# A two-layer hybrid decoder step: one projection stage with the norm's factor behind the products, and prompt attention with four heads to a step

**Trace summary.** One profiled execution on the slowest core, in us unless ns is written; L12 is line 12 of the kernel. 1 busy time (PEld: TensorE's weight loads), 2 busy tenths in 40 slices (PEclk: granted clock), 3 DMA queues, 4 the chain that ended last, 5 costly groups with the idle time before them and its releaser, 6 DMA issues. The chain is left out here.

```text
span 1311.4 us, 19361 instructions; the slowest of 8 cores (1275.5 to 1311.4 us)
## 1 busy us (share of the span) xinstructions
PE 1076.6 (82%) x7300; PEld 941.8 (72%) x7300; DVE 658.3 (50%) x1498; ACT 539.5 (41%) x1040; POOL 222.2 (17%) x245
## 2 busy tenths in 40 slices
PE   0999699859999997599999095874998987389996
PEld 0999699859898996366666083644776776389996
DVE  3874110214545554589888444552433433356673
ACT  4452110232544455377767152332443433244443
POOL 3441000002111110000000503336542110000000
PEclk9999899989999999699999598867889898699999
DMA  6451212441122010711300548684556530735550
GB/s 151 116 132 65 73 60 86 130 132 48 43 95 97 21 65 5 203 43 41 77 1 4 158 85 235 223 230 144 173 170 215 152 92 9 233 134 162 178 161 34
DMA packets 135558, 146.84 MB, mean 112 GB/s; under 512 B 49738, under 2 KB 110234, under 8 KB 133930
## 3 DMA queue, kind: packets, MB, share of 16 engines
q1 hardware_dynamic: 119274, 93.46, 25.9%
q0 software_dynamic: 11520, 40.93, 9.5%
q10 hardware_dynamic: 4672, 11.22, 2.4%
HBM read 120.49 MB, written 25.09 MB: 111 GB/s over the span
## 5 line engine op out<-in xcount | busy, mean ns | idle before, releaser
L273 PE MATMUL projg_acc<-xh,projg_w_hi 128*128 128x412 f32 (+2 forms) x352 | 123.9, 352 | 11.1 <-POOL projg_w_lo L307 11.1
L274 PE MATMUL projg_acc<-xl,projg_w_hi 128*128 128x412 f32 (+2 forms) x352 | 121.9, 346 | 0.0
L275 PE MATMUL projg_acc<-xh,projg_w_lo 128*128 128x412 f32 (+2 forms) x352 | 121.8, 346 | 0.0
L273 PE MATMUL proj_acc<-xh,proj_w_hi 128*128 128x412 f32 (+2 forms) x256 | 85.4, 334 | 17.1 <-DVE proj_w_lo L307 17.1
L307 POOL TENSOR_TENSOR projg_w_lo<-projg_w_raw,projg_w_hi 128x1024 fp32r<-128x1024 f32 x12 | 37.9, 3159 | 331.8 <-ACT projg_w_hi L303 331.8
L766 PEld LDWEIGHTS pattn_out<-pattn_v,pattn_a 128*128 128x128 f32 x528 | 69.2, 191 | 31.9 <-issue 27.7
L1297 POOL DMA_INDIRECT gdn_kvp<-in_pool,gdn_index x64 | 61.7, 963 | 144.1 <-PE gdn_pout L1413 128.3
L274 PE MATMUL proj_acc<-xl,proj_w_hi 128*128 128x412 f32 (+2 forms) x256 | 85.2, 333 | 0.0
L275 PE MATMUL proj_acc<-xh,proj_w_lo 128*128 128x412 f32 (+2 forms) x256 | 85.1, 333 | 0.0
L237 PE MATMUL rows_acc<-rows_hi,xh 128*128 128x260 f32 x272 | 78.9, 290 | 0.4 <-DVE rows_lo L250 0.4
L273 PE MATMUL finish_acc<-finish_xn_hi,finish_w_hi 128*128 128x272 f32 x256 | 74.4, 291 | 4.9 <-DVE finish_xn_lo L2006 4.9
(11 more groups left out here) (316 smaller groups left out, 2694.4 us busy)
## 6 DMA issues: line engine op xcount, KB each, us to landing
finish_w_raw<-in_w_finish SPq DMA_DIRECT2D x48, 512.0 KB, 4.0
tmp_gdn_kv<-projg_y ACTq DMA_DIRECT2D x8, 1028.0 KB, 5.2
proj_w_raw<-in_w_proj SPq DMA_DIRECT2D x16, 512.0 KB, 6.5
gdn_kv<-tmp_gdn_kv SPq DMA_DIRECT2D x16, 512.0 KB, 5.4
rows_x<-in_x SPq DMA_DIRECT2D x15, 512.0 KB, 4.6
projg_w_raw<-in_w_gdn SPq DMA_DIRECT2D x12, 512.0 KB, 4.0
out_vb<-rows_out SPq DMA_DIRECT2D x16, 260.0 KB, 4.7
out_k<-proj_out SPq DMA_DIRECT2D x4, 1028.0 KB, 5.4
```

What stands on the lines that cost most here:

```text
L273: pe.matmul(out, w_hi(c), x_hi(c), start=(c == 0), stop=False)
L274: pe.matmul(out, w_hi(c), x_lo(c), start=False, stop=False)
L275: mm = pe.matmul(out, w_lo(c), x_hi(c), start=False, stop=(c == KC - 1))
```

**Old kernel.**

| what | value |
|---|---|
| time, median of 3 runs (lowest, highest) | 1310.38 us (1304.18, 1350.17) |
| profiled execution, span of its slowest core | 1311.4 us (cores from 1275.5 us) |
| PE busy, DVE busy, ACT busy, POOL busy | 1076.6, 658.3, 539.5, 222.2 us |
| stage rows, first issue to last store's end | about 0 to 139 us, its products from 34.5 us |
| between the products of rows and of proj | 139 to 147 us |
| stage proj, PE busy in 147 to 287 us | 130.6 us |
| between the products of proj and of projg | 287 to 295.3 us |
| stage projg, products | 295.3 to 511.2 us |
| stage pattn | 531 to 727 us, its products from 538.5 us |
| stages gdn and finish | 727 to 1136, 1136 to 1311 us |

**Reference program.**

```python
def rms_norm(x, w):
    xf = x.astype(jnp.float32)
    y = xf * lax.rsqrt(jnp.mean(xf * xf, axis=-1, keepdims=True) + NORM_EPS)
    return (y * w.astype(jnp.float32)).astype(x.dtype)

def ab_mixer(xn, w_in, ...):                 # layer 0, xn = rms_norm(h, norm_w[0]), D_MODEL = 1024
    proj = jnp.einsum('ntd,dc->ntc', xn, w_in)
    sb_q, sb_k, sb_v, sb_z, g_qkv, g_z, g_b, g_a = jnp.split(proj, splits, axis=-1)
    ...
    o_a = stick_breaking_attention(q, keys, vals, sb_bias, q_offset) * jax.nn.silu(sb_z)   # 8 heads of 64
    qkv = jax.nn.silu(causal_conv(g_qkv, gdn_buf, conv_w))      # 4 taps along the tokens
    gq = l2norm(gq) * (GDN_DK ** -0.5); gk = l2norm(gk)         # 4 heads of 128
    ...

# stick-breaking attention: s < t strictly
# z_ts = q_t.k_s/sqrt(D) + b_h, A[t,s] = sigmoid(z_ts) * prod_{s<j<t} (1 - sigmoid(z_tj)), out_t = sum_s A[t,s] v_s
```

**Change tried.** The first three stages become one, `projections`. x is multiplied by the norm's weight only, and split; the norm's factor, from the sums of squares, is applied when a product leaves PSUM. One list of steps orders the work, and every engine walks through it. Two buffers for weights, two for their split parts and a ring of three output buffers serve it; the convolution follows each group of columns. In `prompt_attention` a step takes four heads: a score is a product over 64 partitions, one head in each half of them, and weighted values are products whose output lies in one half of the partitions. The running sum's row moves from the first partition to the last, and with it the value rows and the constants; it is taken from the last 32 partitions.

The list of steps (new lines; declarations and a few waits are cut):

```diff
+def projection_blocks():
+    k = [(SB_LONG, n) for n in range(SBW // P)]
+    q = [(SB_SHORT, n) for n in range(4, 8)]
+    z = [(SB_SILU, n) for n in range(8, 16)]
+    gq, gk, gv = ([(GDN_LONG if part else GDN_SHORT, 3 * h + part) for h in range(GH)] for part in range(3))
+    return [k[0], k[1], q[0], q[1], gk[0], gq[0], gv[0], q[2], k[2], q[3], gk[1], gq[1], gv[1], z[0], k[3], z[1], z[2],
+            gk[2], gq[2], gv[2], z[3], gk[3], gq[3], gv[3], z[4], z[5], z[6], z[7]]
...
+    STEPS = []
+    add = lambda *step: STEPS.append(step)
...
+    add("square", 0)
+    add("scale", 0)
...
+    k0 = 0
+    for j in range(NG):
+        if 0 < j and j + 1 < NG:
+            add("square", j + 1)
+            add("scale", j + 1)
+        add("round", j)
+        add("low", j)
+        if j + NX < NG:
+            add("xload", j + NX)
+        if j == 0:
+            for c in range(2, NRAW):
...
+            add("square", 1)
+            add("scale", 1)
+        if j in (1, 2):
+            add("split", j - 1)
+        if j == 3:
+            add("load", 2)
+        add("mul", ("rows", 0, j))
+        add("ss", j)
+        add("evac", ("rows", 0, j))
+        while k0 < len(CTX) and CTX[k0].stop <= xcols[j].stop:
+            add("mul", ("blk", 0, k0))
+            add("evac", ("blk", 0, k0))
+            k0 += 1
+    for c in range(NRAW):
+        add("rload", 1, c)
+    pending = []
+    for n in range(1, NBLK):
+        if n == 3:
+            for j in range(NG):
+                add("mul", ("rows", 1, j))
+                add("evac", ("rows", 1, j))
+        for g in range(len(groups[n])):
+            add("mul", ("blk", n, g))
+            if g == 0 and n + 1 < NBLK:
+                add("split", n + 1)
+                add("load", n + 2)
+            done = []
+            if is_long[n] and g == 2:
+                for m in pending:
+                    add("sums", m)
+                pending, done = [], pending
+            add("evac", ("blk", n, g))
+            for m in done:
+                add("norm", m)
...
+        if n in gdn:
+            add("silu", n)
+            if n in normed:
+                pending.append(n)
...
@@ PE @@
+            pe.wait_ge(const_set, 3)
+            for step, *a in STEPS:
+                if step == "mul":
+                    it = a[0]
+                    k = number[it]
                     if k >= NB:
+                        pe.wait_ge(*copied(items[k - NB]))
+                    if it[0] == "rows":
+                        _, h, j = it
+                        out = bank(it)[:, 0:HV]
+                        if h == 0:
+                            pe.wait_ge(lowered, j + 1)
...
+                            pe.matmul(out, xh[:, c, toks[j]], r_hi[:, c], start=(c == 0), stop=False)
+                            pe.matmul(out, xl[:, c, toks[j]], r_hi[:, c], start=False, stop=False)
+                            mm = pe.matmul(out, xh[:, c, toks[j]], r_lo[:, c], start=False, stop=(c == KC - 1))
+                    else:
+                        _, n, g = it
+                        cols = groups[n][g]
+                        b = n % 2
+                        out = bank(it)[:, 0:cols.stop - cols.start]
+                        if n == 0:
+                            pe.wait_ge(lowered, chunks_for(cols))
+                        for c in range(KC):
+                            if g == 0 and c % (KC // 2) == 0:
+                                pe.wait_ge(w_ready, 2 * n + c // (KC // 2) + 1)
+                            pe.matmul(out, w_hi[:, b, c], xh[:, c, cols], start=(c == 0), stop=False)
+                            pe.matmul(out, w_hi[:, b, c], xl[:, c, cols], start=False, stop=False)
+                            mm = pe.matmul(out, w_lo[:, b, c], xh[:, c, cols], start=False, stop=(c == KC - 1))
+                    mm.then_inc(product, 1)
+                elif step == "ss":
+                    j = a[0]
+                    w = xcols[j].stop - xcols[j].start
+                    pe.wait_ge(reduced, j + 1)
...
+                    pe.matmul(ss[:, j % 2, 0:w], mean[:], sqs[:, j % 2, P - w:], start=True, stop=True, skip_group_check=True)
+                    pe.matmul(ss[:, j % 2, w:w + 1], sqs[:, j % 2], mean[:, 0:1], start=False, stop=True, skip_group_check=True
...
@@ ACT @@
+            for step, *a in STEPS:
+                if step == "square":
+                    j = a[0]
+                    act.wait_ge(x_in[j % NX], j // NX * 16 + 16)
+                    if j:
+                        act.wait_ge(reduced, j)
+                    nc.scalar.activation(sq_x[:, :, 0:w], x_raw[:, j % NX, :, 0:w], ACT.Square).then_inc(squared, 1)
+                elif step == "round":
+                    j = a[0]
+                    act.wait_ge(scaled, j + 1)
+                    nc.scalar.copy(xh[:, :, xcols[j]], x_raw[:, j % NX, :, 0:w]).then_inc(rounded, 1)
+                elif step == "ss":
+                    j = a[0]
+                    act.wait_ge(summed, j + 1)
+                    nc.scalar.activation(root[:, 0:w + 1], ss[:, j % 2, 0:w + 1], ACT.Ln, bias=eps[:, 0:1]).then_inc(logged, 1)
+                    act.wait_ge(logged, j + 1)
+                    nc.scalar.activation(rstd_x[:, xcols[j]], root[:, 0:w], ACT.Exp, scale=-0.5).then_inc(rooted, 1)
+                    nc.scalar.activation(rstd_t[:, j:j + 1], root[:, w:w + 1], ACT.Exp, scale=-0.5).then_inc(rooted, 1)
+                elif step == "split":
+                    n = a[0]
...
+                    if n >= 2:
+                        act.wait_ge(product, number[last_item(n - 2)] + 1)
+                    for cs in halves:
+                        nc.scalar.copy(w_hi[:, n % 2, cs], w_raw[:, n % 2, cs]).then_inc(w_rounded, 1)
+                elif step == "evac":
+                    it = a[0]
+                    r = ring_at.get(it)
+                    if it[0] == "rows":
+                        act.wait_ge(product, number[it] + 1)
...
+                        act.wait_ge(rooted, 2 * it[2] + 2)
+                        nc.scalar.activation(ring[:, r % NRING, 0:HV], bank(it)[:, 0:HV], ACT.Copy,
+                                             scale=rstd_t[:, it[2]:it[2] + 1]).then_inc(act_out, 1)
...
+                elif step == "silu":
+                    n = a[0]
+                    y_n = y_of(n)[:, 0:width[n]]
+                    act.wait_ge(convolved, gdn.index(n) + 1)
+                    nc.scalar.activation(y_n, y_n, ACT.Silu).then_inc(activated, 1)
+                    if n in normed:
+                        act.wait_ge(activated, gdn.index(n) + 1)
+                        if kind[n] == GDN_LONG and any(kind[m] == GDN_LONG and m < n for m in normed):
...
@@ DVE @@
+            for step, *a in STEPS:
+                if step == "scale":
+                    dve.wait_ge(squared, j + 1)
+                    dve.tensor_tensor(x_j, x_j, norm_w[:].rearrange("p (c o) -> p c o", o=1).to_broadcast([P, KC, w]), ALU.mult
+                                      ).then_inc(scaled, 1)
+                elif step == "low":
+                    dve.wait_ge(rounded, j + 1)
+                    dve.tensor_tensor(xl[:, :, xcols[j]], x_raw[:, j % NX, :, 0:w], xh[:, :, xcols[j]].bitcast(F32), ALU.subtract
+                                      ).then_inc(lowered, 1)
+                elif step == "split":
+                    w_subtract(dve, a[0])
+                elif step == "evac" and not by_act(a[0]):
+                    it = a[0]
...
+                    dve.wait_ge(product, number[it] + 1)
...
+                    if it in ring_at:
+                        dve.tensor_tensor(ring_src(it), bank(it)[:, 0:w], rstd_x[:, cols], ALU.mult).then_inc(dve_out, 1)
+                        continue
...
@@ hybrid_step @@
+    projections(nc, "proj", i, o, tmp)
     with nc.sbuf_tensor("consts", [P, len(CONST), P], F32) as held:
         consts = {s: held[:, n] for n, s in enumerate(CONST)}
-        with nc.sbuf_tensor("xh", [P, KC, T], F32R) as xh, nc.sbuf_tensor("xl", [P, KC, T], F32R) as xl:
-            norm_and_rows(nc, "rows", i["x"], i["norm_w0"], i["w_rows"], i["const"], xh, xl, held[:],
-                          o["vb"], vb_stored)
-            plan = [(CTX, False, o["k"][n * P:(n + 1) * P]) for n in range(SBW // P)]
-            plan += [(OWN_WINDOW, n >= Z0, tmp["win"][n * P:(n + 1) * P]) for n in range(GZ0 + GH)]
-            project(nc, "proj", i["w_proj"], plan, xh, xl, k_stored)
-            project_gdn(nc, "projg", i["w_gdn"], i["par_gdn"], xh, xl, tmp["gdn_kv"], tmp["gdn_q"], o["tail_gdn"],
-                        tail_stored)
-        prompt_attention(nc, "pattn", o["k"], o["vb"], tmp["win"], i["sb_bias"], consts, tmp["mix"])
+        prompt_attention(nc, "pattn", o["k"], o["vb"], tmp["win"], i["sb_bias"], i["const"], held, consts, tmp["mix"])
```

The prompt attention:

```diff
@@ PE @@
+            def carry(s):
+                m, d, at = masked(s)
+                c = where(s)[2]
+                for h in range(2):
```

(160 more changed lines are left out.)

707 lines of the change are left out of this document (344 added, 363 removed).

**Forecast.** The prediction took PE in the projections as the bound. From 1307 us it took 45 for seams, start and tail, added 83 for the first pass and 40 for weight splits, took 32 for attention: 1353, taken as 1350, range 1295 to 1395.

**After the run.** The edit cost 7.5% of the run time.

The changed kernel takes 1405.74 us in the median (1399.87 to 1438.39, 4 runs) beside 1311.18 us before; the ratio is 1.0753 with a 95% interval of 1.0682 to 1.0824. Some runs of every kernel here (that of 1438.39 us among them) are slower as a whole, with a lower granted clock on the cores of one die (a group of four cores), and the ratios and intervals in this document leave them out. The profiled execution has a span of 1399.3 us, against 1311.4 us.

What follows compares the result with a forecast made beforehand.

Steps and rivals of the forecast that it cites:

- Seams, start and tail: Projections: two 8 us seams between three stages removed, products starting at perhaps 20 us instead of 34.5, shorter tail; some 45 us gained.
- The first pass as a loop in program order: First projection pass: 17 chunks of x in strict order, together 9 us each against 4.3 us of PE work; about 83 us lost.
- The 24 products of a chunk: First pass, PE's part of one turn: 24 x 0.125 = 3.0 us.
- more if the half idle PE is granted less clock: First pass: the loss exceeds 83 us if the half idle PE gets less clock; no size given.
- The low part of x: First pass, one step of a chunk's turn: put at 1.2 us.
- sums and waits: First pass, estimated terms of a chunk's turn: sums 0.8 us, waits 0.5 us.
- Two weight buffers and short blocks: Projections, short block behind long delta-rule block: 3 us hidden of 7 to 9 in line; eight times 5 us, 40 us lost.
- Attention: Prompt attention: 34 double steps at 4.3 us, PE needing about 3.4 if array halves overlap; 146 us for 178, 32 us gained.
- The way to the other side: First pass and splits overlap better, loops costing 30 us in place of 123; 1260 us; faster by over 2% given 0.17.

**Why the direction was right and the time 56 us short.**

The main cause of the measured slowdown is the order of the merged stage's list in its first pass, in which 17 chunks of x are prepared and multiplied. ACT prepares the next chunk of x only after it has evacuated the products of the last, so chunk after chunk runs through ACT, DVE and PE in series, 11.0 us each without block products (those of the first block of output channels, which follow every third or fourth chunk). The pass takes 195.9 us for products that need 73 us in the kernel before. With the preparation moved one chunk ahead, same work and same buffers, it took 112.7 us and the kernel 1323.4 us instead of 1405.7.

The prediction said 1350 us in a range of 1295 to 1395, slower by 40 us, and the measured 1405.7 us is above the range. Point by point:

- Seams, start and tail, 45 us gained: the products start at 19.8 us instead of 34.5, the two seams of 8 us are gone, and the attention begins some 4 us after the last product where it began 20 us after. About right, 14.7 + 16 + 16 = 47 us.
- The first pass as a loop in program order that loses 83 us: the mechanism was right, and this is the step that failed, by its size. Lost were 195.9 - 73 = 123 us. The prediction added up 9.07 us a turn (a turn is one chunk); a turn without block products took 11.0 us. Two terms were too small.
  - The 24 products of a chunk were put at 3.0 us. In the turn from 117.33 us they took 4.54 us: the first sixteen come 0.217 us apart at a granted clock of 0.50 (1.2 GHz), after PE had been idle for 6 us, the last eight 0.12 us apart. The granted clock of the whole pass is 0.76 where the value rows had 1.00. In the sixteen chunks after the first the products took 4.3 to 5.3 us, 28 us over the sixteen times 3.0. The prediction named this risk ("more if the half idle PE is granted less clock") and left it at nothing in the sum.
  - The low part of x was put at 1.2 us and took 2.28 us in the ten chunks in which POOL's add of 512 columns runs beside it: 10 x 1.06 = 11 us. With two of POOL's three adds left out its median was 1.48 us and the pass 11.9 us sooner at its end.
  - Against them, sums and waits took 0.7 us a turn where 1.3 had been estimated, 11 us less. The other 12 us or so lie mainly in the first turn (14.3 us) and in four turns with block products (13.5 to 14.9 us from low part to low part), in which DVE evacuates the block before it scales the next chunk. The prediction counted the block's products as work of PE but in no turn of the loop.
- Two weight buffers and short blocks, 40 us lost: the rest of the stage, from 215.7 us to the last product at 653 us, took 437 us for what takes 387 us in the kernel before, 50 us lost. PE waited 55.5 us in it for split weights (a rounded part and a low part, made by ACT and DVE), where the kernel before had some 17 us of waits of all kinds, and its products were 12 us slower in sum (granted clock 0.93, before 0.97 to 1.00). With the split put ahead of silu and square the wait was 27.8 us and the stage 31 us shorter. The chain was named rightly; 40 was 10 us too little.
- Attention, 32 us gained: 26 us. The loop is as computed, steps of 4.35 us (carries start at 702.12 and 706.47 us) against 4.3. But PE's own work in a step is 4.07 us and not 3.4, so PE is nearly as long as the loop; and the first scores start 13.1 us after the stage's first transfer, where they started 7.3 us after it before. The prediction had no term for this start. With this attention alone in the old kernel the time was 0.981 of the old one.
- The way to the other side, loops costing 30 us in place of 123: they cost 173 us (123 and 50). With both orders mended, the preparation one chunk ahead and the split ahead of silu and square, the kernel took 1283.9 us, so that side needed another list, and even then 1260 us was not reached.

Two slips in the prediction's figures changed little. Its sum starts at 1307 us where the kernel before had taken 1310, and 17 turns of 9.07 - 4.3 us are 81 us and not 83. The PE work of the projections, 102 + 209.7 + 131, is 442 us and not 433; it is no term of the sum.

With the measured terms the sum closes on the slowest core: 1311 - 47 + 123 + 50 - 26 - 12 = 1399 us, the profiled span. The 12 us are delta rule and pages, 397 us before and 385 after on the slowest cores, 384 and 383 in the median of the eight: a difference between cores, not a gain. In the median of the eight cores the span grows by 103 us, from 1292 to 1395.

In the attention, products in the two halves of PE's array overlap. One step of PE in the changed kernel (start, duration, operation; each float32 matmul is two records):

```profile
702.12 1.98 PE L805 MATMUL pattn_z<-pattn_sp,consts 128*128 128x512 f32 x4 [0.28 <-DVE pattn_sp L956]
704.04 1.14 PE L828 MATMUL pattn_z<-pattn_q,pattn_k 64*128 64x256 f32 x8
705.10 1.08 PE L843 MATMUL pattn_out<-pattn_a,pattn_v 127*64 127x256 f32 x8
```

The carries move 4 records of 512 columns through the full array in 1.98 us; the scores move 8 records of 256 columns, as many columns, in 1.14 us. In the trace the eight start in four pairs, the two of a pair 0.01 us apart and the pairs 0.2 to 0.3 us apart: two products of 64 partitions run at once. The Trainium skill, page "TensorEngine Tiling (Array Packing)", section "Key Properties", says that different tiles can load weights and multiply in parallel. The trace agrees, by these pairs. The loop from carry to carry goes over DVE; its lines from 690 to 740 us, with busy time, mean ns and idle before:

```profile
L956 DVE SCALAR_TENSOR_TENSOR pattn_sp<-pattn_z,pattn_bias,pattn_t 127x256 f32<-127x256 f32 x44 | 18.2, 477 | 1.0
L945 DVE TENSOR_SCALAR pattn_sp<-pattn_z 32x1024 f32<-32x1024 f32 x12 | 14.8, 1229 | 8.4 <-PE pattn_z L805 8.4
```

DVE's row of 1024 columns (1.23 us) has to follow the carry and precede the next, and so has the first half of the sum. PE is busy for 46.9 of 50 us and waits 0.28 us in each step, so the loop and PE's own work are almost equally long here.

**What to carry to other kernels.**

When several engines walk one list of steps, write the list so that what prepares item j+1 stands ahead of what consumes item j, on every engine; check it by adding up one turn across the engines, since each engine's busy share (here 28% for DVE and 27% for ACT in the pass) looks harmless. A merged stage removes its seams (here 8 us each, and 16 us of tail), but the first pass here paid for its gaps twice, with 80 us of idle PE and with some 43 us of slower products behind the gaps; put a number on both. Where a buffer for weights is freed only at the end of a block, keep its refill ahead of the long elementwise work on the engine that does it (here 31 us of the stage). And compare stages in the median of the cores: the slowest core of one run and that of another can differ by 12 us in a stage that nothing has touched.

**What the runs showed of the hardware.**

DVE and POOL held each other up by whole instructions. When an add of 512 columns on POOL and a product of two SBUF operands on DVE start together, DVE's first goes through, POOL's lasts 2.30 us, and DVE's next waits; when POOL's comes before DVE's, all have their short times:

```profile
113.76 1.22 DVE L589 TENSOR_TENSOR proj_x_raw<-proj_x_raw,proj_norm_w 128x1024 f32<-128x1024 f32 x1 [7.54 <-ACT proj_sq_x L506]
113.81 2.30 POOL L428 TENSOR_TENSOR proj_sq_x<-proj_sq_x 128x512 f32<-128x512 f32 x1 [9.84 <-ACT proj_sq_x L506]
114.90 2.28 DVE L595 TENSOR_TENSOR proj_xl<-proj_x_raw,proj_xh 128x1024 fp32r<-128x1024 f32 x1
```

```profile
65.49 1.29 POOL L428 TENSOR_TENSOR proj_sq_x<-proj_sq_x 128x512 f32<-128x512 f32 x1 [7.52 <-ACT proj_sq_x L506]
```

```profile
68.14 1.22 DVE L589 TENSOR_TENSOR proj_x_raw<-proj_x_raw,proj_norm_w 128x1024 f32<-128x1024 f32 x1
69.27 1.22 DVE L595 TENSOR_TENSOR proj_xl<-proj_x_raw,proj_xh 128x1024 fp32r<-128x1024 f32 x1
```

The first fence is a turn in which both start together, the other two one in which POOL's add comes first. 2.30 against 1.29 us for the same add, and 2.28 against 1.22 us for the same low part: each is longer by about one instruction of the other. The Trainium skill, page "SBUF — State Buffer", section "SBUF: two separate sides", says that the pair of ports which VectorE and GpSimd share is an exclusive lock for the whole instruction, also against VectorE operations with two SBUF inputs where the GpSimd operation reads SBUF. The trace agrees, by these lengths, and so does the run in which two of POOL's three adds for each chunk were left out: the low part then took 1.48 us.

In the first pass PE stood still for 2 to 7 us before each chunk and then worked at its lower clock: in the chunk from 117.33 us with 0.217 us between products for the first two thirds and 0.12 us for the rest, in that from 142.22 us with 0.22 us to its end. With the next chunk prepared ahead the waits inside the pass shrank to some 18 us in all and the granted clock of the pass was 0.92; in the kernel before, where the value rows run without a pause, it was 1.00.
